# The projection products of an encoder trunk walk their rows by 16-byte lines, even lines first, then odd ones

### What does this kernel compute?

```python
def swiglu(h, w_in, w_out):
    gate, up = jnp.split(h @ w_in, 2, axis=-1)
    return (jax.nn.silu(gate) * up) @ w_out
...
x = x + 0.5 * rmsnorm(swiglu(rmsnorm(x, g[0]), ffn_w_in[l, 0], ffn_w_out[l, 0]), g[1])
h = rmsnorm(x, g[2])
m = mla(h, ...) if l % N_MIXERS == 0 else hgrn2(h, ...)
x = x + rmsnorm(m, g[3])
x = x + 0.5 * rmsnorm(swiglu(rmsnorm(x, g[4]), ffn_w_in[l, 1], ffn_w_out[l, 1]), g[5])
```

### Which lines change?

The rows that `mm3` reads as its moving operand (`hi`, `lo`) and the PSUM row that it writes are given to TensorE as a pattern of three dimensions. It takes four consecutive fp32 (16 bytes), skips four, and so on to the end of the row, then returns for the four that were skipped. Reads and writes go in the same order, so each sum lands where it did before. Weights, instruction count, waits and everything outside `mm3` are as before.

```diff
+FOUR = 4
...
+            def lines_by_two(row):
+
+                return row.rearrange("p (c two l) -> p two c l", two=2, l=FOUR)
+
             def mm3(ps, w, hi, lo, start, stop):
 
                 slot, at, n = w
+                ps, hi, lo = lines_by_two(ps), lines_by_two(hi), lines_by_two(lo)
                 first = pe.matmul(ps, w_hi[slot][:, at:at + n], hi, start=start, stop=False)
                 pe.matmul(ps, w_hi[slot][:, at:at + n], lo, start=False, stop=False)
                 return first, pe.matmul(ps, w_lo[slot][:, at:at + n], hi, start=False, stop=stop)
```

### What did one profiled run look like?

One profiled execution on the slowest core, in us unless ns is written; L12 is line 12 of the kernel. 1 busy time (PEld: TensorE's weight loads), 2 busy tenths in 40 slices (PEclk: granted clock), 3 DMA queues, 4 the chain that ended last, 5 costly groups with the idle time before them and its releaser, 6 DMA issues.

```text
span 2026.0 us, 28406 instructions
## 1 busy us (share of the span) xinstructions
PE 2016.1 (100%) x11182; PEld 1672.8 (83%) x11182; DVE 933.6 (46%) x1228; ACT 714.4 (35%) x971; POOL 675.7 (33%) x310
## 2 busy tenths in 40 slices
PE   9999999999999999999999999999999999999999
PEld 7888888888888888888888888888888878888887
DVE  6433421588384343116534411476766776343212
ACT  5222232455342222224222222365655542222221
POOL 4444444220224444442444444200000024444444
PEclk9999999999999999999999999999999999999999
DMA  4233234200222233333223333222222122322332
GB/s 167 94 101 95 91 97 134 95 22 1 73 84 94 93 102 92 96 93 104 83 93 96 101 93 97 81 94 74 75 63 64 64 73 94 102 94 93 96 97 89
DMA packets 54516, 179.49 MB, mean 89 GB/s; under 512 B 6048, under 2 KB 10400, under 8 KB 54432
## 3 DMA queue, kind: packets, MB, share of 16 engines
q1 hardware_dynamic: 54000, 176.73, 27.7%
q10 hardware_dynamic: 432, 1.57, 0.2%
HBM read 176.18 MB, written 2.10 MB: 88 GB/s over the span
## 4 chain that ended last, share of the span: by engine, by line
PE 96%; DVE 2%; ACT 1%; issue 1%; DVEq 0%; ACTq 0%
PE psum L646 28%; PE psum L648 28%; PE psum L647 28%; PE psum L802 2%; PE psum L803 1%; PE psum L808 1%; PE psum L1064 1%; PE psum L1171 1%; ACT prob L1675 0%; PE psum L828 0%; PE psum L834 0%; PE psum L831 0%; PE psum L1251 0%; PE psum L1208 0%; PE psum L1229 0%
## 5 line engine op out<-in xcount | busy, mean ns | idle before, releaser
L572 POOL TENSOR_TENSOR w_lo<-raw,w_hi 128x1024 fp32r<-128x1024 f32 (+1 forms) x276 | 648.8, 2353 | 1298.9 <-ACT w_hi L1468 1298.9
L646 PE MATMUL psum<-xg_hi,w_hi 128*128 128x512 f32 x1735 | 682.3, 393 | 1.0 <-DVE xg_lo L2309 0.5
L648 PE MATMUL psum<-xg_hi,w_lo 128*128 128x512 f32 x1735 | 675.5, 389 | 0.0
L647 PE MATMUL psum<-xg_lo,w_hi 128*128 128x512 f32 x1735 | 675.4, 389 | 0.0
L1468 ACT ACTIVATE w_hi<-raw 128x1024 fp32r<-128x1024 f32 (+1 forms) x332 | 343.1, 1037 | 844.1 <-DMA raw<-w_up 467.8
L646 PEld LDWEIGHTS psum<-xg_hi,w_hi 128*128 128x128 f32 x1735 | 325.7, 188 | 70.3 <-issue 1.6
L648 PEld LDWEIGHTS psum<-xg_hi,w_lo 128*128 128x128 f32 x1735 | 325.7, 188 | 68.7
L647 PEld LDWEIGHTS psum<-xg_lo,w_hi 128*128 128x128 f32 x1735 | 325.8, 188 | 66.9 <-issue 1.2
L646 PE MATMUL psum<-hid_hi,w_hi 128*128 128x512 f32 (+1 forms) x726 | 278.0, 383 | 0.0
L647 PE MATMUL psum<-hid_lo,w_hi 128*128 128x512 f32 (+1 forms) x726 | 277.7, 383 | 0.0
L648 PE MATMUL psum<-hid_hi,w_lo 128*128 128x512 f32 (+1 forms) x726 | 277.7, 383 | 0.0
(11 more groups left out here) (258 smaller groups left out, 1611.8 us busy)
## 6 DMA issues: line engine op xcount, KB each, us to landing
raw<-w_up SPq DMA_DIRECT2D x172, 512.0 KB, 3.5
raw<-w_down SPq DMA_DIRECT2D x64, 512.0 KB, 3.5
raw<-w_hgrn SPq DMA_DIRECT2D x48, 512.0 KB, 3.6
raw<-w_down SPq DMA_DIRECT2D x32, 384.0 KB, 3.1
raw<-w_mla SPq DMA_DIRECT2D x16, 512.0 KB, 3.6
raw<-w_up SPq DMA_DIRECT2D x16, 128.0 KB, 4.4
xt<-x_t SPq DMA_DIRECT2D x8, 256.0 KB, 4.6
out<-xt SPq DMA_DIRECT2D x16, 128.0 KB, 1.7
```

The source lines that it names most:

```text
L572: pool.tensor_tensor(w_lo[slot][:, 0:n], raw[slot][:, 0:n], w_hi[slot][:, 0:n].bitcast(F32), ALU.subtract).then_inc(w_ready, 1)
L646: first = pe.matmul(ps, w_hi[slot][:, at:at + n], hi, start=start, stop=False)
L647: pe.matmul(ps, w_hi[slot][:, at:at + n], lo, start=False, stop=False)
L648: return first, pe.matmul(ps, w_lo[slot][:, at:at + n], hi, start=False, stop=stop)
```

### How long did it take before?

| | |
|---|---|
| time, median of 3 | 2028.28 us (2027.84 to 2028.72) |
| the profiled execution: time, span | 2027.86 us, 2026.0 us |
| TensorE matmul busy | 2016.1 us (100%), 11,182 instructions |
| TensorE weight load busy | 1672.8 us (83%) |
| VectorE, ScalarE, GpSimd busy | 933.6, 714.4, 675.7 us |
| granted TensorE clock | 1.0 of full speed |
| HBM read, mean rate | 176.18 MB, 88 GB/s over the span |

### What was expected?

The prediction took the kernel to be bound by TensorE alone where the change acts, with projection products about 1,702 of 2,026 us. No added instruction, wait or byte and free jumps summed to zero: 2,028 us, range 2,005 to 2,160 us.

### Did it help?

Change in run time: +1.5%.

The kernel became slower: 2059.74 us (2059.2 to 2059.87, three runs) against 2028.28 us, a ratio of 1.0154 with a 95% interval of 1.0131 to 1.0177. That is 31.5 us. The span of the profiled execution went from 2026.0 to 2058.1 us. The granted TensorE clock was 1.0 in both, and the instruction count of every engine is the same.

What follows compares the result with a forecast made beforehand.

Steps and rivals of the forecast that it cites:

- Only the pace of the products can move the end: All engines reading the sums still wait for a whole group, so only the projection products' pace changes the total time.
- 7.5 us of time for each nanosecond of a product: About 7,500 projection products follow without a gap, so each nanosecond one gains or loses is 7.5 us of the total.
- Reading the row in jumps costs nothing: In the projection products, reading 512 columns in runs of four fp32 was likeliest to add zero, giving 2,028 us.
- The unit: In the strongest other side, the price was counted per jump, 128 per projection product.
- The PSUM write, of which no row spoke: The projection products' jumping write of their sums, shown by no profile row, was included in the likeliest sum of zero.
- The strongest other side: If masked scores' 3 ns pays for 12.4 runs, 128 jumps cost 31 ns per product: about 2,260 us; no own chance.
- Within 0.2%: Outcome case for the whole kernel: time within 0.2% of the time before; chance 0.50.
- slower: Outcome case for the whole kernel: the change makes it slower; chance 0.37.

### Why was the prediction right in its path and wrong in its sum?

The main cause: TensorE takes the moving row more slowly in the new order while it loads the next product's weights. A block, three products of 512 columns, went from 680.4 to 693.6 ns, which makes 32.5 us over 2,454 blocks. The loss is on the read side and tied to the weight load. With the reads alone in the new order the kernel took 2060.15 us, with the PSUM writes alone 2027.80 us (2028.28 before, 2059.74 with the change). When each weight load read one column 128 times, at an unchanged 188 ns, the same order cost 10.6 us instead of 31.5.

- **Only the pace of the products can move the end.** Right. The chain that ended last was TensorE to 96% before and after, instruction counts are equal, the entry products (391 and 392 ns) and the recurrence's scores outside the change kept their times, and the blocks' 32.5 us account for the span's 32.1 us.
- **7.5 us of time for each nanosecond of a product.** Right: 13.3 ns a block is 4.4 ns a product, which gives 33 us.
- **Reading the row in jumps costs nothing, so 2,028 us.** Wrong, and this is the term that failed. It was put at 0 and measured 4.4 ns a product. It rested on the recurrence's masked scores, small products whose 32 columns, read in crossed runs, cost hardly more than plain ones (12.3 against 12.1 and 11.7 ns). Those products are a different case: 32 columns wide instead of 512, and overlapping one another, since 12.3 ns is less than the 13.3 ns that 32 columns take at 2.4 GHz. The prediction noted that they may have slack to hide a jump and still let them set the likeliest case.
- **The unit was wrong as well.** The prediction asked what a jump costs and counted 128 runs. With 15 jumps (runs of 32 elements) the kernel took 2099.05 us, with 63 jumps 2067.87 us, with 127 jumps 2059.74 us, with three 2028.19 us. No price per jump, and none per pattern, gives that list. For products of 256 columns the new order is even faster (359.4 to 353.3 ns a block).
- **The PSUM write, of which no row spoke.** It was counted as free with the rest, and it is: 2027.80 us with writes in lines alone.
- **The strongest other side, a price of 0.24 ns for each jump and 2,260 us.** The direction came true, with 31 ns a product foreseen and 4.4 measured. Its 3 ns for a masked score were a difference of durations (202 against 199 ns). The kernel pays by the distance between starts, where the same products differ by 0.2 to 0.6 ns.
- **The range of 2,005 to 2,160 us** held the time by luck: it reached far on the slow side because of a price per jump, which the runs with other numbers of jumps rule out. "Within 0.2%" was the likeliest case, at 0.50, and did not come; "slower" had 0.37.

What is shown is that the price of an order changes with the lines that the weight load reads and does not add to the load's own: runs of 32 cost 71.0 us beside the ordinary load and 30.4 us beside the load that reads one column, where an addition would have given about 2,115 us instead of 2075.05. It fits that the two streams hinder each other where their lines fall into the same part of SBUF at the same time, but that is argued and not shown. No run had a moving stream without a weight load beside it, so part of the price may belong to the moving read itself; how large that part is stays open. The one-column loads also change the values that are multiplied, and no run separates that from the addresses. Wrong values alone need not cost time: the kernel with only the writes reordered also computed other values and took 2027.80 us. Which address bits decide stays open.

The Trainium skill, "TensorE: Matmul & The Clock Gate", section "Step-by-step: what each phase is for", says that "Loading the next tile's weights doesn't steal SBUF read bandwidth from the running matmul." The runs here do not agree that the matmul is left untouched: with only the columns of the weight load changed, a block went from 680.4 to 687.6 ns. The measurement decides, though it does not show that read bandwidth is what was lost.

The Trainium skill, "SBUF — State Buffer", section "Specifications (TRN2)" and the note on cachelines in section "Door 1: The DMA port swizzle", asks for two hits on a 16-byte line for full bandwidth and says that any non-contiguous PSUM pattern significantly slows matmuls. The plain row and runs of four or 32 fp32 all take four fp32 from a line in turn, yet runs of four lost 1.5% and runs of 32 lost 3.5%, so two hits on a line were not enough here. The PSUM write with jumps lost nothing (ratio 1.0001). The Trainium skill, "Advanced Engine Details and Errata", section "PSUM Cachelines", repeats the sentence on PSUM and adds that every two consecutive elements should be contiguous for best throughput. The write in runs of four keeps to that narrower wish, and its time agrees with it; no run here breaks it.

### What carries over to other kernels?

Where fp32r products of 512 columns follow each other without a gap, leave the moving row in its plain order, or jump in pieces of 512 bytes, which cost nothing here; a finer order was dearer at 16, 32 and 128 bytes. A stepped PSUM write in runs of 16 bytes was free, so a reordering can be put on the write side. To judge such a change, do not take a price from small or packed products: time a few products of the same width and with the same weight load beside them, over many starts, since a loss of 4 ns is hidden in a view that prints 10.

### What did the runs show of the hardware?

- The distance between starts of these fp32r products is the streaming time plus an overhead that is no constant of the engine. At 2.4 GHz (granted clock 1.0) 512 columns are 213.3 ns, and the rest was 13.5 ns with plain rows, 17.9 ns in runs of four, 23.3 ns in runs of 32 and 15.9 ns with plain rows beside a one-column weight load. Even in the kernel before, with one order and one kind of load throughout, 78 of the 2,334 distances between blocks were 684 to 698 ns where the median is 680; some of them, as at 1364.32 us, come right behind small products. What sets that is not shown.
- The three products of a block, alike in form, are not alike in pace after the change. By the medians over the trace their distances are 228, 232 and 233 ns, where before they were 226 to 227.
- At 256 columns the signs turn. Against 359.4 ns a block with plain rows, runs of four took 353.3 ns, runs of eight 350.6 ns, and plain rows with a one-column load 343.5 ns.
